# Log gates earlier, pooling from running sums, states per head on column halves

**Trace summary.** One profiled execution on the slowest core, in us unless ns is written; L12 is line 12 of the kernel. 1 busy time (PEld: TensorE's weight loads), 2 busy tenths in 40 slices (PEclk: granted clock), 3 DMA queues, 4 the chain that ended last, 5 costly groups with the idle time before them and its releaser, 6 DMA issues.

```text
span 811.9 us, 10608 instructions
## 1 busy us (share of the span) xinstructions
PE 807.3 (99%) x4228; PEld 691.2 (85%) x4228; DVE 489.4 (60%) x659; ACT 419.3 (52%) x579; POOL 33.6 (4%) x36
## 2 busy tenths in 40 slices
PE   9999999999999999999999999999999999999998
PEld 8988888888788888888889888888878888888887
DVE  6764586445854854655685546854656567556563
ACT  8575566456743444433575646573475535344331
POOL 0011000000001001000000200000000010010000
PEclk9999999999999999999999999999999999999999
DMA  8785664443644553566556757544457435545553
GB/s 328 266 301 207 231 198 162 162 130 131 210 157 143 175 173 128 187 202 205 184 183 213 248 198 223 183 149 136 134 171 230 142 128 182 182 133 202 181 184 131
DMA packets 41986, 150.48 MB, mean 185 GB/s; under 512 B 4801, under 2 KB 5313, under 8 KB 41809
## 3 DMA queue, kind: packets, MB, share of 16 engines
q1 hardware_dynamic: 41328, 146.82, 54.7%
q0 software_dynamic: 176, 1.77, 0.5%
q10 hardware_dynamic: 432, 1.22, 0.4%
HBM read 147.69 MB, written 2.10 MB: 184 GB/s over the span
## 4 chain that ended last, share of the span: by engine, by line
PE 97%; ACT 1%; DVE 1%; issue 1%; ACTq 0%; DVEq 0%
PE pair L426 65%; PE pair L371 7%; PE bank L371 6%; PE bank L373 4%; PE pair L373 4%; PE bank L453 3%; PE bank L368 1%; PE bank L724 1%; PE bank L556 1%; PE bank L714 1%; PE bank L354 1%; PE bank L638 1%; PE bank L675 0%; PE bank L603 0%; PE bank L663 0%
## 5 line engine op out<-in xcount | busy, mean ns | idle before, releaser
L1012 DVE TENSOR_TENSOR lo<-raw,hi 128x1024 fp32r<-128x1024 f32 (+3 forms) x272 | 315.6, 1179 | 205.9 <-ACT hi L756 204.1
L756 ACT ACTIVATE hi<-raw 128x1024 fp32r<-128x1024 f32 (+3 forms) x272 | 271.4, 1022 | 183.9 <-PE pair L426 83.7
L426 PE MATMUL pair<-hi,xT_lo 128*128 128x512 f32 (+1 forms) x768 | 295.2, 384 | 0.0
L426 PE MATMUL pair<-lo,xT_hi 128*128 128x512 f32 (+1 forms) x768 | 295.1, 384 | 0.0
L426 PE MATMUL pair<-hi,xT_hi 128*128 128x512 f32 (+1 forms) x768 | 292.7, 391 | 0.1
L426 PEld LDWEIGHTS pair<-hi,xT_hi 128*128 128x128 f32 x768 | 144.4, 188 | 29.1 <-DVE lo L1012 1.8
L426 PEld LDWEIGHTS pair<-hi,xT_lo 128*128 128x128 f32 x768 | 144.1, 188 | 28.1
L426 PEld LDWEIGHTS pair<-lo,xT_hi 128*128 128x128 f32 x768 | 144.5, 188 | 26.4 <-issue 0.3
L371 PE MATMUL pair<-yT,hi 128*128 128x512 f32 x256 | 90.0, 396 | 0.1
L371 PE MATMUL bank<-yT,hi 128*128 128x512 f32 x224 | 79.0, 395 | 0.0
L373 PE MATMUL bank<-yT,lo 128*128 128x256 f32 x256 | 71.4, 279 | 0.0
(11 more groups left out here) (146 smaller groups left out, 567.4 us busy)
## 6 DMA issues: line engine op xcount, KB each, us to landing
raw<-stream SPq DMA_DIRECT2D x272, 512.0 KB, 4.2
xT<-x_in SPq DMA_DIRECT2D x8, 256.0 KB, 6.9
consts<-consts_in POOLq DMA_DIRECT2D x1, 1664.0 KB, 8.3
out<-xT SPq DMA_DIRECT2D x3, 512.0 KB, 6.9
mats<-mats_in ACTq DMA_DIRECT2D x2, 576.0 KB, 5.5
out<-xT SPq DMA_DIRECT2D x4, 128.0 KB, 1.8
consts<-consts_in POOLq DMA_DIRECT2D x1, 64.0 KB, 4.2
gains_all<-gains_in ACTq DMA_DIRECT2D x1, 40.0 KB, 3.3
```

The lines of the kernel that those rows point to most:

```text
L426: return nc.tensor.matmul(pair[a][m][:, 0:width], x_part[:, slots[i], m * P:(m + 1) * P], w_part[r][:, i * 512:i * 512 + width], start=(sl ...
L756: nc.scalar.activation(cut[0], cut[1], ACT.Copy).then_inc(rounded[r].sem, 1)
L1012: nc.vector.tensor_tensor(cut[0], cut[1], cut[2].bitcast(F32), ALU.subtract).then_inc(split[r].sem, 1)
```

**Old kernel.**

| | before |
|---|---|
| median of 3 runs | 813.63 us (813.58 to 813.74) |
| the profiled execution's own time | 813.71 us |
| span in its profile | 811.9 us |
| TensorE busy | 807.3 us (99%) |
| VectorE busy | 489.4 us (60%) |
| ScalarE busy | 419.3 us (52%) |
| TensorE's granted clock | full in all 40 slices |

**Computes.**

```python
# B: log gates, per direction
la_f = log_sigmoid(a_f @ wa2_f + ba_f) / 16        # a_f: 16 columns of h @ w_in
cum = cumsum(log_a, axis=time)
q_t, k_t = q * exp(cum), k * exp(-cum)
kv = einsum('ncd,nce->nde', k * exp(last - cum), v)  # a head's state, 64 x 128
o = tril(q_t @ k_t.T) @ v + q_t @ state_before
# C: pooling, group g of 128 columns, window w in (2, 4, 8, 16)
cs = concat([0, cumsum(u, axis=time)])
pooled = (cs[hi] - cs[lo]) / (hi - lo) - u          # lo, hi = clip(t -+ w//2, 0, 256)
y_c = silu(gate) * ((pooled @ pool_w[g]) * pool_scale)
# D: q = rmsnorm(q_lat) @ wq_b, kv = rmsnorm(kv_lat) @ wkv_b, then softmax attention
```

**Modification.** Three parts. The product that gives the log gates, with the ScalarE and VectorE work on it up to the differences from the middle sums, moves from behind granule 65 to behind granule 28; the log gates get a buffer of their own. For the pooling, TensorE transposes the input, VectorE makes running sums, takes window differences, mends the edges and subtracts the input, where before TensorE multiplied by a constant band matrix and ScalarE copied. The state product makes each head's 64 x 128 block alone, in one half of the output's partitions, where before two heads made one 128 x 256 block of which half was used. Positions of later small work move by two to four granules.

```diff
+                granules(28)
+
+                pe.wait_ge(*aT_ready.at(l, MT))
+                pe.wait_ge(*lkT_ready.at(l, 2))
+                pe.wait_ge(*mats_loaded.at(l, 16))
+
+                for f in range(2):
+                    for d in range(2):
+                        rows, at = slice(64 * d, 64 * d + 64), M_WA + d * 2 * P + f * P
+                        mm = nc.tensor.matmul(bank[2 + d][:, f * SEQ:(f + 1) * SEQ], mats[rows, at:at + P],
+                                              aT[rows].rearrange("p m t -> p (m t)"), start=True, stop=True)
+                        if f:
+                            mm.then_inc(la_filled.sem, 1)
...
                 pe.wait_ge(*yD_ready.at(l, 8))
                 pe.wait_ge(*probsT_ready.at(l, 4))
+                pe.wait_ge(*u_ready.at(l, MT))
+                for f in range(2):
+                    turn(f, [u[:, m, g * P:(g + 1) * P] for g in (2 * f, 2 * f + 1)
+                             for m in range(MT)]).then_inc(tu_filled.sem, 1)
                 turn_y(2, gate0, yD_filled)
-
-
-                pe.wait_ge(*u_ready.at(l, MT))
-                band = const("band").rearrange("p (g s t) -> p g s t", g=4, s=MT)
-                for f in range(2):
-                    for i, g in enumerate((2 * f, 2 * f + 1)):
-                        acc = bank[f][:, i * SEQ:(i + 1) * SEQ]
-                        nc.tensor.matmul(acc[:, 0:POOL_REACH], u[:, 0, g * P:(g + 1) * P], band[:, g, 0, :],
-                                         start=True, stop=False, skip_group_check=True)
-                        mm = nc.tensor.matmul(acc[:, SEQ - POOL_REACH:SEQ], u[:, 1, g * P:(g + 1) * P],
-                                              band[:, g, 1, :], start=False, stop=True,
-                                              skip_group_check=True)
-                    mm.then_inc(cp_filled.sem, 1)
-                granules(63)
-                pe.wait_ge(*pooled_ready.at(l, 2))
+                granules(66)
+                pe.wait_ge(*pooled_ready.at(l, 4))
...
-                granules(65)
+                granules(68)
                 pe.wait_ge(*yC_ready.at(l, 2))
                 turn_y(0, gate1, yC_filled)
...
                 pe.wait_ge(*picked_ready.at(l, 2))
                 for d in range(2):
 
-
                     for a in range(2):
-                        mm = nc.tensor.matmul(bank[2 + d][:, a * 2 * HD:(a + 1) * 2 * HD],
-                                              k_dec[:, d, a * P:(a + 1) * P],
-                                              v_b[:, d, a * 2 * HD:(a + 1) * 2 * HD], start=True, stop=True)
+                        for i in range(2):
+                            h = 2 * a + i
+                            mm = nc.tensor.matmul(bank[2 + d][64 * i:64 * i + 64, a * HD:(a + 1) * HD],
+                                                  k_dec[:, d, h * GLA_DK:(h + 1) * GLA_DK],
+                                                  v_b[:, d, h * HD:(h + 1) * HD], start=True, stop=True)
                     mm.then_inc(kv_filled.sem, 1)
-                granules(85)
+                granules(81)
 
...
-                                state[rows, d, f, i * HD:(i + 1) * HD], start=False, stop=True,
+                                state[rows, d, f, :], start=False, stop=True,
...
+                splits(31)
+                for d in range(2):
+                    act.wait_ge(*la_filled.at(l, d + 1))
+                    chained(nc.scalar.activation(la[:, d, :], bank[2 + d][:], ACT.Abs))
+                splits(32)
+                for d in range(2):
+                    chained(nc.scalar.activation(la[:, d, :], la[:, d, :], ACT.Exp, scale=-1.0))
+                splits(33)
+                for d in range(2):
+                    nc.scalar.activation(la[:, d, :], la[:, d, :], ACT.Ln, bias=1.0).then_inc(soft_ready.sem, 1)
                 splits(34)
                 take("wq1", lambda m: q_sb[:, m, 2:4, :].rearrange("p h c -> p (h c)"), lq_rs, q_ready, cols=2 * QK_W)
...
+                act.wait_ge(*mid_ready.at(l, 1))
+                nc.scalar.activation(e_mid[:].rearrange("p d f o -> p (d f o)"), sum_mid[:].rearrange("p d f o -> p (d f o)"),
+                                     ACT.Exp, scale=1.0 / GLA_TAU).then_inc(e_mid_ready.sem, 1)
                 splits(38)
                 act.wait_ge(*lk_rs_ready.at(l, 1))
+                act.wait_ge(*rel_ready.at(l, 2))
                 take("wkv0", lambda m: kv_sb[:, m, 0:2, :].rearrange("p h c -> p (h c)"), lk_rs, kv_ready)
...
+                chained(nc.vector.memset(sums[:, :, :, 0:1], 0.0))
+                for d in range(2):
+                    splits(33 + d)
+                    dve.wait_ge(*soft_ready.at(l, d + 1))
+                    nc.vector.scalar_tensor_tensor(out=la[:, d, :], in0=bank[2 + d][:], scalar=0.0, in1=la[:, d, :],
+                                                   op0=ALU.min, op1=ALU.subtract).then_inc(la_ready.sem, 1)
+                    dve.wait_ge(*la_ready.at(l, d + 1))
+                    for f in range(2):
+                        gate = la[:, d, f * SEQ:(f + 1) * SEQ]
+                        nc.vector.tensor_tensor_scan(sums[:, d, f, 1:SEQ + 1], gate, gate, 0.0, ALU.add, ALU.bypass
+                                                     ).then_inc(summed.sem, 1)
+                splits(35)
+
+                middles = sums[:, :, :, GLA_MID:GLA_MID + P + 1:P]
+                for d in range(2):
+                    dve.wait_ge(*summed.at(l, 2 * d + 2))
+                    nc.vector.tensor_tensor(la[:, d, :].rearrange("p (f m t) -> p f m t", f=2, m=MT),
+                                            sums[:, d, :, 1 - d:1 - d + SEQ].rearrange("p f (m t) -> p f m t", m=MT),
+                                            bcast(middles[:, d].rearrange("p f (m o) -> p f m o", o=1), 3, P),
+                                            ALU.subtract).then_inc(rel_ready.sem, 1)
+                nc.vector.tensor_tensor(sum_mid[:], middles[:, :, :, 1:2], middles[:, :, :, 0:1], ALU.subtract
+                                        ).then_inc(mid_ready.sem, 1)
                 for m in range(MT):
                     splits(36 + m)
                     dve.wait_ge(*q_squared.at(l, m + 1))
...
                 take("gqk", lambda m: zb[:, m].rearrange("p a c -> p (a c)"), x_rs, zb_ready)
                 for d in range(2):
+                    splits(61 + d)
                     act.wait_ge(*rel_ready.at(l, d + 1))
                     for dst, sign in ((e_pos, 1.0 - 2.0 * d), (e_neg, 2.0 * d - 1.0)):
                         nc.scalar.activation(dst[:, d].rearrange("p f t -> p (f t)"), la[:, d, :], ACT.Exp,
                                              scale=sign / GLA_TAU).then_inc(e_ready.sem, 1)
+                splits(63)
+                round_tiles(0, yD_filled, yTD_rounded, yT_hi, 2, G_Y + SLOT["D"], slot0=SLOT["D"])
+                splits(68)
+                act.wait_ge(*pooled_ready.at(l, 4))
+                take("gv", lambda m: v_b[:, m, :], x_rs, v_b_ready)
+                splits(70)
+                round_tiles(0, yC_filled, yTC_rounded, yT_hi, 0, G_Y + SLOT["C"], slot0=SLOT["C"])
+                splits(75)
                 act.wait_ge(*yD_filled.at(l, 2))
                 take("gg", lambda m: gate0[:, m, :], x_rs, gate0_ready, func=ACT.Silu)
+                splits(76)
                 act.wait_ge(*kn_filled.at(l, 1))
...
+                chained(nc.vector.memset(before[:, :, 0:POOL_EDGE + 1], 0.0))
+                splits(61)
+                for g in range(4):
+                    dve.wait_ge(*tu_filled.at(l, g // 2 + 1))
+                    if g == 2:
+                        splits(62)
+                    nc.vector.tensor_tensor_scan(before[:, g, POOL_EDGE + 1:POOL_EDGE + 1 + SEQ],
+                                                 bank[g // 2][:, g % 2 * SEQ:(g % 2 + 1) * SEQ], u[:, 0, 0:SEQ], 0.0,
+                                                 ALU.add, ALU.bypass).then_inc(u_summed.sem, 1)
+                dve.wait_ge(*u_summed.at(l, 4))
+                chained(nc.vector.tensor_copy(before[:, :, POOL_EDGE + 1 + SEQ:],
+                                              bcast(before[:, :, POOL_EDGE + SEQ:POOL_EDGE + SEQ + 1], 2, POOL_EDGE - 1)))
                 splits(63)
                 lo_tiles(yTD_rounded, yTD_ready, yT_hi, yT_lo, 2, G_Y + SLOT["D"], slot0=SLOT["D"])
 
                 splits(64)
+                for g, w in enumerate(POOL_WINDOWS):
+                    late, early = POOL_EDGE + w // 2, POOL_EDGE - w // 2
+                    chained(nc.vector.tensor_tensor(window[:, g, :], before[:, g, late:late + SEQ],
+                                                    before[:, g, early:early + SEQ], ALU.subtract))
+                edge = const("edge").rearrange("p (e g t) -> p e g t", e=2, g=4)
+                for e, at in enumerate((0, SEQ - POOL_EDGE)):
+                    cut = window[:, :, at:at + POOL_EDGE]
```

(122 more changed lines are left out.)

**Effect.** Change in run time: +0.4%.

The changed kernel takes 816.82 us (median of 6 runs, 816.62 to 816.93), the kernel before 813.59 us (6 runs, 813.45 to 813.74): a ratio of 1.004, 95% interval 1.0027 to 1.0052. It is 3.2 us slower, inside the forecast range, twice as far from the old time as the 1.6 us of the prediction's sum.

A forecast was written before the change was run, and what follows sets the result against it. TensorE, busy 99% of the span and fed by a ring of four weight granules, was taken as the bound. Savings of 2.0 us and losses of 2.8 us a layer gave +1.6 us; leaning slightly lower, 814.8 us, range 811.6 to 817.4.

The forecast's parts named there:

- the prediction's sum: Whole kernel: 2.0 us saved and 2.8 us lost per layer, so +0.8 us a layer, +1.6 us in all.
- band products out, transposes in: Pooling: eight transposes replace the 1.86 us of band products on TensorE, saving 0.99 us a layer.
- states per head on column halves: State product, 1.73 us: sixteen column-half passes should cost 1.09 us, less some restart, saving 0.4 us a layer.
- log gates: old hold-up gone: Old place of the log gates: their VectorE work held one granule up, 6.05 us for 5.49; saves about 0.6 us.
- log gates: granule 36 late: Latent product: granule 36 rounded after scans and differences, its split behind a 0.94 us reduction; costs an estimated 0.9 us.
- pooling: granules 61 and 64 late: Pooling: TensorE stands about 1.4 us at granule 61, perhaps 0.5 us more from window differences ahead of granule 64.
- TensorE is the pace: Whole kernel: TensorE, busy 99% of the span, sets the end; only its saved columns or late splits count.
- The sum as written, 2.4 less 0.87: Granule 61: scans of 1.27 us and a split of 1.16 us, against 0.87 us of gate transposes as cover.
- the list of waits: Losses per layer: waits at granule 61, ahead of granule 64 and at granule 36, together 2.8 us.
- The strongest way to the other side: Latent stage absorbs its load and granule 61 waits only 0.5 us: 811.2 us; faster by over 0.2% had chance 0.2.
- Two rivals: Posed with the follow-up runs, not in the prediction: VectorE's amount of pooling work, or the early log gates, causes the loss.

**Why the prediction was right on the side and short on the size.**

The change made the kernel 3.2 us slower (813.59 to 816.82 us) because VectorE now twice a layer waits for transposes of TensorE's with no granule split ahead, so that TensorE stands right behind those transposes. Splitting the next two granules before the wait, the work unchanged, took 4.2 us off at the pooling and 2.3 us at branch B's queries and keys, and with both orders mended the kernel took 810.17 us, 3.4 us less than the kernel before (813.55). The two waits cost 6.6 us (816.82 less 810.17); the rest of the change gains 3.4.

Per layer, by terms (there are two layers; a positive number is time lost):

| term | predicted us | measured us | from |
|---|---|---|---|
| band products out, transposes in | -0.99 | -0.98 | trace: 1.86 for the bands before, 0.88 more of transposes after (1.75 less 0.87) |
| states per head on column halves | -0.4 | -0.5 | that part alone in the kernel before: 813.58 to 812.53 |
| log gates: old hold-up gone | -0.6 | -0.67 | trace of that part alone: 19.95 us from the transposes at 191.50 to those at 211.45; before 21.93; 1.31 of it is the moved product |
| log gates: granule 36 late | +0.9 | +0.58 | trace: between two sets of transposes 48.44 us for 46.55 (57.23 to 105.67 and 57.48 to 104.03), less the moved product's 1.31 |
| pooling: granules 61 and 64 late | +1.9 | +2.1 | splitting 61 and 62 first: 816.82 to 812.63 |
| branch B: granule 70 late | none | +1.15 | splitting 70 and 71 first: 816.82 to 814.53 |
| sum | +0.8 | +1.68 | the whole kernel: +1.6 |

The moved product costs 1.31 us and not only its own 1.06, since the two granules behind it take 5.72 us where two usually take 5.47. The chain of waits of the kernel before:

```profile
190.79 1.06 PE bank L618 x8
191.85 5.72 PE pair L426 x24
```

This goes away at the old place and comes back at the new one, so it is no part of either wait. The starts of the late products agree: 0.59 us at granule 36 in the changed kernel, and 0.35 and 0.24 us at the two late granules of the kernel before. No run has the pooling alone with its order mended; what the other parts leave of the 3.4 us for it (813.55 less 810.17, less 1.05 for the states and 0.16 for the gates) is 1.1 us a layer, near the 0.98 of the table.

- Right: that TensorE is the pace, so that its saved columns count in full. The terms of the bands and of the states came out within 0.1 us of the forecast.
- Right: that VectorE reaches the pooling's wait with granule 60 split and none behind it, and that this makes TensorE stand for 1.4 us at granule 61. By starts it is 1.41 us: 176.79 to 178.99 in the changed kernel, where 0.79 is the distance without a wait. Granule 64 had a second, smaller stand, as forecast. (The sum as written, 2.4 less 0.87, gives 1.5. And of the three granules split ahead in the kernel before, two were left at the gate transposes: TensorE had used granule 60.)
- Right in its mechanism, half too high in size: the latent product's stand at granule 36, 0.58 us for 0.9. The forecast had VectorE's split behind the scans, the differences and a reduction of the squares, and that order is the cause: with the differences (and ScalarE's small exponential behind them) moved behind granule 36, that granule came in time. The kernel as a whole got no faster by it, 818.27 us for 816.82, because the keys' tile shares the sums' buffer and TensorE then stood at granules 37 and 39.
- Right: what the old place of the log gates cost, about 0.6 us. The move of the log gates alone is worth nothing, 813.39 beside 813.55 us: what it gains at the old place it loses at granule 36.
- The step that failed: the list of waits. The prediction looked for an empty ring where VectorE waits for the pooled input and did not do the same for its wait for branch B's queries and keys. Before, `splits(75)` stood ahead of that wait, with the transposes at granule 72; the change left `splits(70)` there, with the transposes at granule 70. That is 1.15 us a layer which the sum of 0.8 lacked. Without it the measured terms add to 0.5, so two errors partly cancelled: a wait left out, and granule 36 put too high.

That the measured time lies inside the stated range owes something to the range's width: it reached from 2 us below the old time to 4 us above it. Within 0.2% of the old time was held the likeliest (0.41) and did not come; slower by more had 0.39. The strongest way to the other side, a latent stage that absorbs its load and a granule 61 that waits only 0.5 us (811.2 us), did not come either: the stands were 0.58 and 1.41 us.

Two rivals fell. The pooling's added work on VectorE (its busy time went from 489.4 to 500.7 us) is not what costs: with the order mended all of it is still done, and the granules run through. And the early log gates are no main part of the loss, since alone they leave the time as it was.

The Trainium skill, "TensorE: Matmul & The Clock Gate", section "Architectural detail: the array is 16× 32×32, not 1× 128×128", says that VectorE's queue is strictly first in, first out. The trace agrees in the place that counts here: the split of granule 61 ran at 177.82 us, behind the first two scans that stood ahead of it in the program.

**What to carry to other kernels.**

Where one engine both feeds the bottleneck and does side work, count at each of its waits how many pieces the bottleneck still has in hand when the wait begins; a wait for the bottleneck itself needs at least as many pieces ahead as the answer and the work behind it take. When work moves, go through every such wait that the move touches, not only the new one: here the two lines `splits(63)` and `splits(72)` turned 816.82 us into 810.17. Moving work out of one stretch buys nothing if it stands ahead of a piece that is due in the next: the log gates' move alone left 813.55 us at 813.39.

**What the runs showed of the hardware.**

Matrix products into one half of the output's partitions ran beside each other: sixteen passes of 128 columns in 1.02 us, where sixteen transposes of 128 columns took 1.75 and eight passes of 256 columns on the whole array 1.73; the row halves' sixteen took 1.09 before and after. The Trainium skill, "TensorEngine Tiling (Array Packing)", section "Theoretical Speedup", gives up to twice for a small dimension of at most 64. The trace has 1.7 times.

The switch isn't free. Behind the column halves three granules took 8.38 us, as the chain of waits of the changed kernel shows, and where nothing is switched three take 8.19:

```profile
235.12 8.38 PE pair L429 x36
...
278.30 8.19 PE pair L429 x36
```

With this 0.2 us the states' part gives 0.5 us a layer and not 0.71, as measured. Behind products on row halves the next two granules took 5.67 us (221.67) where two take 5.47. The Trainium skill, "TensorEngine Tiling (Array Packing)", section "Key Properties", says that a change of the tiling mode drains TensorE. The 0.2 us agrees with that, though no run here parts the drain from the first weights' load.

VectorE's running sum of 128 x 256 took as long from TensorE's accumulators as from the log gates' buffer: two scans in 1.27 us at the pooling (176.55 us) and two in 1.27 at the log gates (91.42 us).
